# Feed-forward convolution on VectorE instead of GpSimd, in a hybrid decoder step on eight cores

### What does this kernel compute?

```python
D_MODEL, CONV_W, D_FF = 2048, 3, 5504

def causal_dwconv(x, prefix, w):            # 3 taps along the positions
    k, t = w.shape[0], x.shape[1]
    xx = jnp.concatenate([prefix.astype(x.dtype), x], axis=1)
    y = xx[:, 0:t] * w[0]
    for j in range(1, k):
        y = y + xx[:, j:j + t] * w[j]
    return y, xx[:, -(k - 1):]              # the state: the last two rows

def conv_ffn(hn, w_up, w_fconv, w_down, prefix):
    up = hn @ w_up                          # 2048 -> 2 * 5504
    up_c, state = causal_dwconv(up, prefix, w_fconv)
    g, u = jnp.split(up_c, 2, axis=-1)
    return (jax.nn.silu(g) * u) @ w_down, state
```

### What was edited?

The five tensor operations and the state's copy into `ext` move from GpSimd's loop to a function of VectorE. It is called once the w_lo of the units up to U_UP + 12 + 5 and U_UP + 20 + 5 is issued. GpSimd keeps the two copies into `st_out` and the product `hid`; VectorE now waits for `hid` of the chunk before and for the taps' load.

```diff
--- before.py
+++ after.py
@@ -578,21 +578,11 @@
                 n = CHUNKS[c]
                 for k in range(2):
                     p = 2 * c + k
-                    e, o, t = e_t[k][:, 0:n, :], cvf[k][:, 0:n, :], tmp[:, 0:n, :]
-
-                    def tap(j):
-                        return f_taps[:, p, 0:n, j:j + 1].broadcast_to([P, n, NQ - 2])
-
+                    e = e_t[k][:, 0:n, :]
                     pool.wait_ge(ext_ready, 2 * c + k + 1)
                     nc.gpsimd.tensor_copy(st_out[:, p, 0:n, 0:2], e[:, :, NPQ - 2:NPQ]).then_inc(st_done, 1)
                     nc.gpsimd.tensor_copy(st_out[:, p, 0:n, 2:4], e[:, :, NQ - 2:NQ]).then_inc(st_done, 1)
-                    order(nc.gpsimd.tensor_copy(e[:, :, QS - 2:QS], f_st[:, p, 0:n, :]))
-                    order(nc.gpsimd.tensor_tensor(o, e[:, :, 0:NQ - 2], tap(0), ALU.mult))
-                    order(nc.gpsimd.tensor_tensor(t, e[:, :, 1:NQ - 1], tap(1), ALU.mult))
-                    order(nc.gpsimd.tensor_tensor(o, o, t, ALU.add))
-                    order(nc.gpsimd.tensor_tensor(t, e[:, :, 2:NQ], tap(2), ALU.mult))
-                    nc.gpsimd.tensor_tensor(o, o, t, ALU.add).then_inc(conv_done, 1)
-                    pool.wait_ge(conv_done, 2 * c + k + 1)
+                pool.wait_ge(conv_done, 2 * c + 2)
                 if c:
 
                     pool.wait_ge(h_lo_done, c)
@@ -1737,10 +1727,37 @@
                 dve.wait_ge(h_hi_done, c + 1)
                 tt(h_lo[c % 2][:, 0:n, 2:NQ], hid[:, 0:n, :], h_hi[c % 2][:, 0:n, 2:NQ], ALU.subtract).then_inc(h_lo_done, 1)
 
+            def convolve(c, k):
+                n, p = CHUNKS[c], 2 * c + k
+                e, o, t = e_t[k][:, 0:n, :], cvf[k][:, 0:n, :], tmp[:, 0:n, :]
+
+                def tap(j):
+                    return f_taps[:, p, 0:n, j:j + 1].broadcast_to([P, n, NQ - 2])
+
+                dve.wait_ge(ext_ready, 2 * c + k + 1)
+                if c:
+                    dve.wait_ge(hid_ready, c)
+                order(copy(e[:, :, QS - 2:QS], f_st[:, p, 0:n, :]))
+                tt(o, e[:, :, 0:NQ - 2], tap(0), ALU.mult)
+                order(tt(t, e[:, :, 1:NQ - 1], tap(1), ALU.mult))
+                order(tt(o, o, t, ALU.add))
+                order(tt(t, e[:, :, 2:NQ], tap(2), ALU.mult))
+                tt(o, o, t, ALU.add).then_inc(conv_done, 1)
+                dve.wait_ge(conv_done, 2 * c + k + 1)
+
+            dve.wait_ge(ff_in, 32)
             for what, c in FF_ORDER:
-                if what == "up" and c:
-                    upto(U_UP[c] + (15 if c == NG - 1 else 7) + SP)
-                    hidden_low(c - 1)
+                if what == "up":
+                    if c and c < NG - 1:
+                        upto(U_UP[c] + 7 + SP)
+                        hidden_low(c - 1)
+                    upto(U_UP[c] + 12 + SP)
+                    convolve(c, 0)
+                    if c == NG - 1:
+                        upto(U_UP[c] + 15 + SP)
+                        hidden_low(c - 1)
+                    upto(U_UP[c] + 20 + SP)
+                    convolve(c, 1)
             past(U_DN[NG - 2] + 1)
             hidden_low(NG - 1)
             upto(N_UNITS)
```

### Where does the old version spend its time?

How to read it: one execution, slowest core, us unless ns; L and a number is a source line. 1 busy time by engine, 2 the same in 40 slices (tenths; PEclk the granted TensorE clock), 3 DMA queues, 4 the chain that set the end, 5 groups by cost and what they waited for, 6 DMA issues and landing times.

```text
span 787.0 us, 10431 instructions; the slowest of 8 cores (781.6 to 787.0 us)
## 1 busy us (share of the span) xinstructions
PE 743.4 (94%) x3861; PEld 516.6 (66%) x3861; DVE 634.9 (81%) x662; ACT 527.6 (67%) x651; POOL 287.8 (37%) x255
## 2 busy tenths in 40 slices
PE   4899999999999879999999899999999999999985
PEld 3899998675676437967656566665566665545643
DVE  3968434849967799665599899999899998898986
ACT  4945133558747787464497788878688877677775
POOL 1000001100401340100019768594756847282861
PEclk9999999999999999999899999999999999999999
DMA  9962224998998999999999999999999999999992
GB/s 246 329 208 79 84 81 119 194 309 264 339 316 257 317 280 291 319 317 344 318 332 342 317 341 321 335 328 327 347 320 343 323 336 324 338 337 311 336 331 90
DMA packets 62330, 224.12 MB, mean 285 GB/s; under 512 B 7547, under 2 KB 7625, under 8 KB 61744
## 3 DMA queue, kind: packets, MB, share of 16 engines
q1 hardware_dynamic: 59920, 216.91, 86.2%
q0 software_dynamic: 2208, 6.48, 2.9%
q10 hardware_dynamic: 152, 0.07, 0.0%
HBM read 221.95 MB, written 1.48 MB: 284 GB/s over the span
## 4 chain that ended last, share of the span: by engine, by line
PE 63%; DMA 15%; DVE 14%; ACT 3%; POOL 2%; issue 2%; SPq 0%; ACTq 0%; DVEq 0%
PE ps L934 34%; PE ps L916 14%; DVE w_lo L1337 12%; PE ps L1291 8%; DMA w_raw<-in_wall 7%; DMA more_raw<-in_wall 4%; DMA mv_t<-in_wall 3%; ACT w_hi L632 2%; PE ps L947 2%; DMA m_raw<-in_mem 2%; DVE m_lo L1630 1%; PE ps L958 1%; PE ps L1252 1%; POOL st_out L587 1%; PE ps L1080 0%
## 5 line engine op out<-in xcount | busy, mean ns | idle before, releaser
L1337 DVE TENSOR_TENSOR w_lo<-w_raw,w_hi 128x1024 fp32r<-128x1024 f32 (+1 forms) x194 | 247.4, 1302 | 79.1 <-ACT w_hi L632 75.6
L632 ACT ACTIVATE w_hi<-w_raw 128x1024 fp32r<-128x1024 f32 (+2 forms) x196 | 202.7, 1045 | 121.1 <-PE ps L934 52.8
L934 PE MATMUL ps<-w_hi,c_hi 128*74 128x512 f32 (+1 forms) x368 | 146.0, 397 | 7.5 <-DVE w_lo L1337 5.7
L934 PE MATMUL ps<-w_hi,c_lo 128*74 128x512 f32 (+1 forms) x368 | 143.7, 391 | 0.0
L934 PE MATMUL ps<-w_lo,c_hi 128*74 128x512 f32 (+1 forms) x368 | 143.5, 390 | 0.0
L1337 DVE TENSOR_TENSOR w_lo<-more_raw,w_hi 128x1024 fp32r<-128x1024 f32 (+1 forms) x92 | 124.5, 1381 | 5.1 <-ACT w_hi L632 4.7
L632 ACT ACTIVATE w_hi<-more_raw 128x1024 fp32r<-128x1024 f32 (+1 forms) x92 | 95.6, 1045 | 24.0 <-DMA more_raw<-in_wall 12.0
L934 PEld LDWEIGHTS ps<-w_hi,c_hi 128*74 128x74 f32 x368 | 52.8, 143 | 51.1 <-DVE w_lo L1337 22.7
L587 POOL COPY st_out<-ext 128x8 f32<-128x8 f32 (+1 forms) x22 | 31.6, 1438 | 117.6 <-ACT ext L857 117.4
L934 PEld LDWEIGHTS ps<-w_lo,c_hi 128*74 128x74 f32 x368 | 52.8, 144 | 30.7 <-issue 0.4
L1291 PE MATMUL ps<-w_hi,h_hi 128*74 128x512 f32 x172 | 68.5, 398 | 2.3 <-DVE w_lo L1337 2.2
(11 more groups left out here) (347 smaller groups left out, 1412.6 us busy)
## 6 DMA issues: line engine op xcount, KB each, us to landing
w_raw<-in_wall SPq DMA_DIRECT2D x188, 512.0 KB, 11.6
more_raw<-in_wall SPq DMA_DIRECT2D x87, 512.0 KB, 17.9
y_raw<-in_wall SPq DMA_DIRECT2D x26, 512.0 KB, 16.8
row_raw<-in_wall SPq DMA_DIRECT2D x25, 512.0 KB, 18.2
mk_t<-in_wall SPq DMA_DIRECT2D x22, 512.0 KB, 11.7
mv_t<-in_wall SPq DMA_DIRECT2D x21, 512.0 KB, 12.3
kc<-in_wall SPq DMA_DIRECT2D x11, 512.0 KB, 18.5
vc<-in_wall SPq DMA_DIRECT2D x10, 512.0 KB, 18.8
```

Source lines behind the costliest of these rows:

```text
L632: nc.scalar.activation(dst, src, ACT.Copy).then_inc(hi_ready, 1)
L934: m = nc.tensor.matmul(out, a[:, k, s:e], w, start=first and b == 0 and t == 0, stop=last and b == len(ks) - 1 and t == 2)
L1337: tt(w_lo[:, n % SP, 0:w], raw_of(n), w_hi[:, n % SP, 0:w], ALU.subtract).then_inc(lo_ready, 1)
```

### What were the times without the change?

| | before |
|---|---|
| Time, median of 3 (lowest to highest) | 790.15 us (789.33 to 791.11) |
| Profiled execution: its own time | 788.87 us |
| Its span, slowest core (range of the cores) | 787.0 us (781.6 to 787.0) |
| Mean granted TensorE clock, dies 0 and 1 | 0.986, 0.987 |
| Busy: TensorE / VectorE / ScalarE / GpSimd | 743.4 / 634.9 / 527.6 / 287.8 us |
| Bytes moved, mean rate | 224.12 MB, 285 GB/s |

### What happened to the run time?

The kernel needs nearly the same time, 0.2% more.

| | before | after |
|---|---|---|
| Time, median of 12 runs each, taken side by side | 789.58 us | 791.61 us |
| Ratio after to before, 95% interval | | 1.002 (1.0011 to 1.003) |
| Profiled execution: its own time | 788.87 us | 790.03 us |
| Its span, slowest core | 787.0 us | 788.2 us |
| Busy: TensorE / VectorE / ScalarE / GpSimd | 743.4 / 634.9 / 527.6 / 287.8 us | 737.6 / 637.6 / 528.8 / 104.6 us |

The kernel became slower by 0.2%, 1.6 us with an interval of 0.9 to 2.4 us. GpSimd lost 183 us of busy time and VectorE gained 2.7, although the whole convolution moved to it. In some executions the cores of one die had a lower clock and the time was longer (up to 857.8 us after the change): the ratios leave these out, the medians count them, and where a profiled execution was such a one the rows are of a core of the other die.

What follows compares the result with a forecast made beforehand. The prediction took VectorE to pace the early feed-forward stage and weight landings the late part, hiding the early loss. To 790.15 us it added 2 for the last convolution and 1 for small losses: 793.0 us, range 789.8 to 798.0.

Steps and rivals of the forecast that it cites:

- the sum of the loss: Over the kernel: plus 2 us for the last convolution and 1 us for small losses, 790.15 + 3 = 793 us.
- The direction, and the place of the loss: Slower, chance 0.60; at the end, the last convolution, about 2.2 us on VectorE, makes the next unit's w_lo that much later.
- The size at the end: In TensorE's last run, from 760.37 us: the delayed w_lo, with few landings left to wait for, adds 2 us.
- Small losses in the tight balance add 1 us: Feed-forward stage: VectorE, TensorE and DMA need nearly the same time a chunk, so small losses add 1 us.
- the margin: Feed-forward stage from 413 us: the late landings hide the early loss, with only some 2 us to spare over the stage.
- The estimate of VectorE's load: Per chunk of 24 units: 24 x 1.14 + 2 x 2.6 + 0.44, plus 1.5 for remaining collisions, 34.5 us.
- The late part is paced by the landings: Late feed-forward stage: once the stock of landed weights is used up, DMA sets the pace, 38 us a chunk.
- The way to a faster kernel: Last stretch: undisturbed w_lo lets VectorE regain the 2 us before TensorE runs dry, ending at 789.5 us; chance of faster 0.13.

### Why was the prediction right in its direction and too large in its size?

**The main cause.** The prediction was 793.0 us, 2.85 us above its baseline of 790.15; measured were 791.61 us beside 789.58, by the ratio 1.6 us more. The kernel is 0.2% slower because of one convolution out of 22, the last. VectorE does it for 2.15 us at the one place where TensorE is about to run without weights and no later wait hides the delay. With that one convolution alone moved to VectorE, the stretch from ScalarE's last table load to the last output store took 28.12 to 28.14 us on every core, as with all 22 moved (28.12), against 26.92 before; the time had the ratio 1.0016, with an interval (0.9989 to 1.0044) that does not exclude 1. With all but that one moved, the time was that of before: ratio 1.0001 (0.999 to 1.0013).

**The step that failed: the sum of the loss.** It had two terms, 2 us for the last convolution and 1 us for small losses in the balance before it. The first measured 1.2 us, the second nothing that these runs can tell from zero.

**The direction, and the place of the loss: right.** The prediction said that the last convolution makes the w_lo of the next unit of weights later by about 2.2 us and that TensorE's last run ends later for it. The convolution took 2.15 us (759.81 to 761.96), that w_lo came 1.92 us later, and the last run did end later.

**The size at the end: too large, 1.2 us and not 2.** The term took nearly the convolution's length as the delay. It left out, at this place, what it counted in the middle: before, GpSimd's own last convolution stretched the same w_lo operations, where an undisturbed one takes 1.21 us. Before the change, VectorE:

```profile
758.86 1.45 DVE L1337 TENSOR_TENSOR w_lo<-w_raw,w_hi 128x1024 fp32r<-128x1024 f32 x1 [1.90 <-ACT w_hi L632]
760.24 1.57 DVE L1337 TENSOR_TENSOR w_lo<-mv_t,w_hi 128x1024 fp32r<-128x1024 f32 x1
761.73 1.67 DVE L1337 TENSOR_TENSOR w_lo<-vc,w_hi 128x1024 fp32r<-128x1024 f32 x1
```

and GpSimd beside it:

```profile
759.31 1.42 POOL L593 TENSOR_TENSOR tmp<-ext,f_taps 128x216 f32<-128x216 f32 x1
760.80 1.51 POOL L594 TENSOR_TENSOR cvf<-cvf,tmp 128x216 f32<-128x216 f32 x1
762.39 1.51 POOL L600 TENSOR_TENSOR hid<-cvf,cvf 128x216 f32<-128x216 f32 x1
```

After the change the first two take 1.23 us; the third still takes 1.66, beside the product that stayed on GpSimd. So TensorE was held back here already: before, the next three units of weights came 1.49 to 1.59 us apart to it, where it needs 1.38 us for one. Measured from the table load, the w_lo behind the convolution (mv_t) starts at 5.92 us instead of 4.00, 1.92 us more; the fifth one after it starts at 12.35 instead of 11.23, 1.12 us more. TensorE itself begins that unit 7.20 instead of 5.62 us behind the table load (763.24 us after, 761.86 before), 1.58 us later, and, once it no longer waits, is 1.36 us behind on this core, as is the last store; on the mean of the cores the store is 1.20 us later.

**"Small losses in the tight balance add 1 us": not found, and the margin was far too small.** The prediction held that VectorE, needing 34.5 us a chunk of 24 units against TensorE's 33.4, would pace the early part, with a margin of some 2 us over the whole stage. A chunk took 33.85 to 33.94 us after and 33.77 before, and TensorE was full: VectorE was level with it, not slower. That the early balance is tight was right: with one of the two convolutions done twice in each of chunks 1 to 5, a chunk took 36.2 us, longer by the whole added work. What was wrong is what this costs in the end: 11.5 us of added work left the time where it was, 791.46 against 791.61 us. TensorE caught up late, where after the change it has gaps (35.96 of 40 us busy from 690 us on). The margin over the stage is some 10 us at least, as the intervals of the two times leave 2 us open.

**The estimate of VectorE's load: the new work nearly right, the work given back too low.** A convolution of 288 elements took 2.54 us against the 2.6 estimated. Of the collisions, the prediction let 1.5 us a chunk remain beside 27.4 us of undisturbed subtractions; VectorE was busy 39.05 of 40 us early, which is 33.0 us of a chunk and not 34.5. In all, 44.2 us came back on w_lo against 47.1 us of new work (413 to 760 us). That this refund carries the change was shown by taking it away: with GpSimd repeating the operations on tiles of its own, the kernel took 833.34 us, though the stretching then fell on VectorE's convolutions (their operations 643 to 998 ns instead of 458, all but the first) and hardly on w_lo. The Trainium skill, SBUF — State Buffer, section "SBUF: two separate sides", says that VectorE with two SBUF inputs and GpSimd hold one port pair for a whole instruction while the other waits. The traces agree: a w_lo wholly beside GpSimd takes 1.69 to 1.83 us instead of 1.21, longer by 0.48 to 0.62 us, and a GpSimd operation of this kind takes 0.55 to 0.68 us when it does not wait.

**The late part is paced by the landings: right.** The DMA share stays at 0.99 to 1.01 from 413 to 760 us in both kernels while TensorE has gaps, and the latest core reaches the last table load at 756.04 us after, 756.24 before.

**The way to a faster kernel did not happen.** The prediction gave a chance to undisturbed subtractions in the last stretch winning back the 2 us before TensorE ran dry. They win back about 0.8 us on the slowest core (2.15 us of convolution, 1.36 us of delay).

**Left open.** 1.6 us were measured (0.9 to 2.4), and the end explains 1.2. Whether the remaining 0.4 us exist cannot be told from these runs. It was not tried whether the last convolution, spread as single operations between the subtractions, would cost less.

### What carries over to other kernels?

Work moved from GpSimd to a VectorE that streams two-input operations can be almost free, because what GpSimd did was already being paid for in stretched VectorE operations: compare the same group's busy time with and without GpSimd beside it before adding up the new work. A long stretch that ends up waiting for a transfer queue forgives an engine that works on what has landed a good deal, as long as it falls behind early and can catch up: here some 10 us, though the engine had no room in the chunks where the work was added. The last piece of a pipeline forgives nothing, so cost each moved item by its place and look at the last one by itself, with what the other engine was already costing there.

### What did the runs show of the hardware?

With VectorE and GpSimd both on short operations of 288 elements, both were slowed: VectorE's took 643 to 998 ns instead of 458 in four of the five operations, and GpSimd's 770 to 1165 ns (means), where one that met none takes 670. When GpSimd ran beside the long subtractions, its operations took mostly 1.4 to 1.7 us; in some stretches (743.71 to 747 us before the change) only GpSimd was longer, 1.19 to 1.41 us for operations that took 0.18 to 0.55 us at 756.95 to 757.9 us, and VectorE's 1.21 us stayed as they were. So a busy GpSimd need not slow VectorE; that has to be read from VectorE's own durations.
